# Two transformer stacks on one core: the products of ones behind the norms are left out

## The edit

The function `keep_busy` and its three calls (behind the residual products, ahead of the qk projection, ahead of the first kv projection of the second stack) are taken out. All else stays.

```diff
--- before.py
+++ after.py
@@ -580,11 +580,6 @@
                     pe.matmul(PS[:, bank, cols], lhs, SQ(nsq[0] - 1)[:, 0:width], start=(i == 0), stop=(i == n - 1))\
                         .then_inc(sem("sq_used"), 1)
 
-            def keep_busy(n):
-
-                for _ in range(n):
-                    pe.matmul(PS[:, 7, 0:P], ones[:], ones[:], start=True, stop=True)
-
             def residual_product(name, hi, lo, full, mean, **more):
 
 
@@ -601,9 +596,6 @@
                     nsq[0] += 8
                     pe.wait_ge(sem("sq_used"), nsq[0])
                     pe.matmul(PS[:, 5, r], ones[:], RSTD[:, r], start=True, stop=True).then_inc(sem("xsum"), 1)
-                if name != "g1out1":
-                    keep_busy(({True: 20, False: 15} if mean else {True: 20, False: 13})[full])
-
 
             pe.wait_ge(sem("cond"), 1)
             first_modulation()
@@ -650,7 +642,6 @@
                 if g == 5:
                     gate_columns()
 
-            keep_busy(18)
             linear("qk", *mx, each=("xc_lo", 0), behind=behind_qk)
 
             def gate_tile(h, b):
@@ -816,7 +807,6 @@
                 full = l == 0
                 if l == 0:
                     sum_squares(8, 5, slice(0, T), ones[:], T)
-                    keep_busy(20)
                 linear(f"kv{l}", *hx(True), each=("h_lo", 8 * (4 + 2 * l)))
                 r, n = rng(full), (T if full else CTX)
                 zp, wo = LIN[f"z{l}"], LIN[f"wo{l}"]
```

## The program it belongs to

```python
def reference(x, c, ctx, ...):
    x = first_block(x, c, ctx, ...)      # layer_norm(ALPHA * x + gate * mixer), then the same with the conv FFN
    return second_block(x, c_2, ctx_2, ...)   # x + gate * mixer(modulate(rms_norm(x))), then the same with the MLP

def rms_norm(x, g):
    xf = x.astype(jnp.float32)
    y = xf * lax.rsqrt(jnp.mean(xf * xf, axis=-1, keepdims=True) + EPS)
    return (y * g.astype(jnp.float32)).astype(x.dtype)
```

## Where the time went without the edit

| | before |
|---|---|
| median of 3 runs | 2576.35 us (2571.98 to 2581.91) |
| profiled execution | 2577.39 us, span 2575.7 us |
| TensorE (PE) busy | 2442.6 us, 95% |
| TensorE weight load (PEld) busy | 1956.4 us, 76% |
| VectorE (DVE) busy | 1620.5 us, 63% |
| ScalarE (ACT) busy | 1028.7 us, 40% |
| mean granted TensorE clock | 0.974 of full |

### One profiled run, no edit

One profiled execution on the slowest core, in us unless ns is written; L12 is line 12 of the kernel. 1 busy time (PEld: TensorE's weight loads), 2 busy tenths in 40 slices (PEclk: granted clock), 3 DMA queues, 4 the chain that ended last, 5 costly groups with the idle time before them and its releaser, 6 DMA issues. The chain is left out here.

```text
span 2575.7 us, 30970 instructions
## 1 busy us (share of the span) xinstructions
PE 2442.6 (95%) x12242; PEld 1956.4 (76%) x12242; DVE 1620.5 (63%) x2607; ACT 1028.7 (40%) x1561; POOL 30.7 (1%) x64
## 2 busy tenths in 40 slices
PE   7999999999999999998899998999999999878997
PEld 3878877866686888886668996666788888757997
DVE  7776665444476886766457675577765454576654
ACT  2322312255524322225445445465431232466543
POOL 0000000010000000000000000000000000000000
PEclk9999999999999999999999998999999999988999
DMA  8355444531341454342314652212345443222653
GB/s 320 104 206 195 163 147 164 215 144 68 145 178 53 157 176 159 136 155 81 111 50 137 186 186 83 77 50 66 109 146 196 155 172 123 78 78 87 197 179 116
DMA packets 95803, 357.16 MB, mean 139 GB/s; under 512 B 10969, under 2 KB 11353, under 8 KB 93353
## 3 DMA queue, kind: packets, MB, share of 16 engines
q1 hardware_dynamic: 93082, 339.37, 38.1%
q0 software_dynamic: 2576, 15.82, 1.7%
HBM read 349.90 MB, written 5.24 MB: 138 GB/s over the span
## 5 line engine op out<-in xcount | busy, mean ns | idle before, releaser
L1537 DVE TENSOR_TENSOR w_lo<-raw,w_hi 128x1024 fp32r<-128x1024 f32 (+1 forms) x456 | 543.4, 1209 | 353.7 <-ACT w_hi L1025 353.4
L1025 ACT ACTIVATE w_hi<-raw 128x1024 fp32r<-128x1024 f32 (+1 forms) x456 | 461.6, 1041 | 543.7 <-PE PS L526 531.6
L526 PE MATMUL PS<-h_hi,w_hi 128*128 128x512 f32 (+1 forms) x1528 | 525.7, 344 | 19.7 <-DVE h_lo L1646 8.8
L526 PE MATMUL PS<-h_hi,w_lo 128*128 128x512 f32 (+1 forms) x1528 | 522.8, 342 | 0.0
L526 PE MATMUL PS<-h_lo,w_hi 128*128 128x512 f32 (+1 forms) x1528 | 522.7, 342 | 0.0
L526 PEld LDWEIGHTS PS<-h_hi,w_hi 128*128 128x128 f32 x1528 | 289.0, 189 | 64.0 <-issue 13.2
L526 PEld LDWEIGHTS PS<-h_lo,w_hi 128*128 128x128 f32 x1528 | 289.2, 189 | 35.7 <-issue 0.2
L526 PEld LDWEIGHTS PS<-h_hi,w_lo 128*128 128x128 f32 x1528 | 289.1, 189 | 35.7
L526 PE MATMUL PS<-hid_lo,w_hi 128*128 128x512 f32 (+1 forms) x864 | 292.2, 338 | 0.0
L526 PE MATMUL PS<-hid_hi,w_hi 128*128 128x512 f32 (+1 forms) x864 | 292.2, 338 | 0.0
L526 PE MATMUL PS<-hid_hi,w_lo 128*128 128x512 f32 (+1 forms) x864 | 292.2, 338 | 0.0
(11 more groups left out here) (342 smaller groups left out, 3498.7 us busy)
## 6 DMA issues: line engine op xcount, KB each, us to landing
raw<-in_weights SPq DMA_DIRECT2D x434, 512.0 KB, 4.5
ada_ring<-in_ada SPq DMA_DIRECT2D x176, 512.0 KB, 3.7
raw<-in_weights SPq DMA_DIRECT2D x22, 384.0 KB, 4.0
qk<-in_ada SPq DMA_DIRECT2D x4, 1024.0 KB, 10.8
xv<-in_ada SPq DMA_DIRECT2D x4, 1024.0 KB, 12.8
m_hi<-h_spill POOLq DMA_DIRECT2D x4, 1024.0 KB, 7.8
wgt<-in_x SPq DMA_DIRECT2D x2, 1024.0 KB, 22.4
h_spill<-h_hi POOLq DMA_DIRECT2D x1, 2048.0 KB, 9.4
```

What stands on the lines that cost most here:

```text
L526: mm = pe.matmul(out, a, b, start=(k == 0 and i == 0), stop=(k == ph.k_tiles - 1 and i == 2))
L1025: act.activation(w_hi[:, s, 0:w], raw[:, s, 0:w], ACT.Copy).then_inc(sem("w_hi"), 1)
L1537: dve.tensor_tensor(w_lo[:, s, 0:w], raw[:, s, 0:w], w_hi[:, s, 0:w].bitcast(F32), ALU.subtract)\
```

## A guess before measuring

TensorE carries the span (95% busy), with VectorE and ScalarE chains bounding the norm gaps. Two gaps at 2.5, four at about 1 and qk near zero were summed to about 8 us, giving 2584 us, range 2574 to 2596.

## Timing with the edit

Run time stayed within half a per cent, up by 0.29%.

The changed kernel takes 2586.18 us (median of 16 runs, 2582.62 to 2592.22), the kernel before 2578.36 us (16 runs, 2571.98 to 2583.96). The ratio is 1.0029, interval 1.0019 to 1.0039: 7.8 us slower. The profiled execution took 2586.78 us, its span is 2585.1 us, 9.4 us longer than the profiled one of before, and its mean granted TensorE clock is 0.964 of full, against 0.974.

The account below looks back on a forecast made before the run.

Parts of the forecast that it names:

- two gaps at 2.5: Gaps behind the first mixer norm and second feed-forward layer's full-width norm: front products start at half clock, 2 to 3 us each.
- four at 1: Four remaining gaps: first products are paced by VectorE's operand slices, slow products partly hidden, 0.5 to 1.5 us lost each.
- the near-zero one: Ahead of the qk projection: filler ends about 314, operand is there about 312.3; removal frees at most 1.7 us, net near zero.
- The products of ones were off the path: In nine gaps the 161 unread products mostly fill waiting for VectorE's operand; after the first norm, 1.12 us remained before real work.
- When the clock falls and comes back: In unfilled gaps: clock falls to half about 1.3 us after the last product, returns only after about 6 us of further work.
- Where VectorE paces the products, half clock is partly hidden: In the remaining gaps VectorE's operand slices pace the first products, so slow products cost only 0.5 to 1.5 us each.
- Nothing lost at the two gaps where the clock fell in spite of the filler: After the 30 and 40 products at 1569 and 2199 us the clock fell even with filler, so removal loses nothing.
- The strongest way to the other side: Stuttering, VectorE-paced products keep the clock low; every gap costs 2.5 us, kernel about 2596 us; over 0.5% slower had chance 0.28.

## Review

### Why the prediction was right

The forecast was 2584 us, within 0.5% and a little slower, from a sum of about 8 us; measured were 2586.18 us and 7.8 us more than before. The mechanism was right. The closeness of the number is in part luck: the terms as written (two gaps at 2.5, four at 1) add to 9 us, not 8, and the same terms, with the near-zero one, as read from two traces of the changed kernel add to 6.3 and 4.2 us. What the times show beyond these, no run places. Times that name a gap are those of the kernel before. Point by point:

- **The products of ones were off the path.** Right. TensorE's busy time fell by 25.5 us in the traces, and its waits for VectorE's operand slices grew by 26 us. The span did not get shorter by it.
- **The main cause: at two gaps the products that follow run at half clock.** Right, and shown. Behind the first layer's mixer norm and its feed-forward norm, each operand slice makes twelve products ready (four tiles), and TensorE paces itself. With the gap idle the granted clock is at 0.50 when they start, they stand 0.43 us apart instead of 0.23, and the gap loses 2.39 and 2.38 us; 2.5 each had been forecast. With the products of ones left out in those two gaps alone the kernel took 2581.73 us, 4.5 us more than before (ratio 1.0022, interval 1.0011 to 1.0033), which is over half of the whole loss. A second trace of the changed kernel had 1.36 and 1.39 us.
- **When the clock falls and comes back.** Right in kind, not in size. The forecast had it fall about 1.3 us after the last product and come back after about 6 us of work. At the first of these gaps it fell 4.1 us after the last product ahead had ended (799.3 to 803.4 us) and 5.2 us in the second trace (796.5 to 801.7), and came back 5.4 and 3.0 us after the first product behind. That is why one trace lost 2.4 us there and the other 1.4.
- **Where VectorE paces the products, half clock is partly hidden.** Right, and more so than forecast. In the first gap itself, with the products behind it put in an order that takes three of them per operand slice, leaving the gap idle moved the later products by 0.01 us although the clock fell, and the kernel took 2581.53 us against 2582.55 with that gap filled.
- **Four of the remaining gaps at about 1 us each.** This is the mis-sized term. The prediction had these gaps paced by VectorE's slices. In the traces of the two runs of the changed kernel, the gap of the latent mixer norm had 0.84 and 0.51 us and that of the last MLP norm 0.99 and 0.78 (a run that kept the filler there had 1.03 as well, so that one may not be the change's), while the gaps at 1587 us (ahead of the second stack's first projection) and 1827 us (ahead of its first MLP) had nothing: at the former the first ten products take 4.66 us at half clock and 4.67 at full, and at the latter a trace that keeps the filler lost 1.58 us. That is under 2 us for the four instead of 4. Behind the latent mixer norm the filler had not held the clock either: in the trace of the kernel before it fell to half 2.0 us after the start of the first product there, and stayed so from 1370.4 to 1373.8 us.
- **Nothing lost at the two gaps where the clock fell in spite of the filler.** Right as a sum. (The falls were at 1575.2 and 2206.6 us; the forecast's 1575.6 and 2206.8 misread stretches of 1 us with a mean clock of 0.58 and 0.81, which are 0.16 and 0.63 us at full and the rest at half.) From 1560 to 1605 us the changed kernel's trace even gained 2.7 us and gave 2.6 back between 1640 and 1700 us. Around 2199 us it was 0.8 us faster than the trace before, but so were, by 0.9 to 1.6 us, three traces that keep the filler there; that gain is not shown to be the change's.
- **The projection ahead of which the filler stood in the way (qk).** Right: up to 1.7 us of gain and near zero in the end had been forecast. From the last product ahead of it to its first it took 2.72 us (311.03 to 313.75) instead of 4.17 (309.80 to 313.97), 1.45 us less, and by 340 us the net gain was 0.3 us; in the two later traces without the filler it was a loss of 0.1 us, with the clock at half from 313.5 to 317 us.
- **The strongest way to the other side**, that every gap would cost 2.5 us because products that stutter (three, then a wait for VectorE) never bring the clock back, did not happen. The clock did stay low for long at two such gaps of the changed kernel, from 1834.3 to 1844.5 us and from 2202.9 to 2216.6 us, and came back; the first lost 0.02 us, and the second, 0.8 us faster than the trace before, lies within what the traces with the filler show there (0 to 1.6 us faster). The stuttering products don't need the full clock.

What stays open: with the products of ones left out in the other seven gaps alone the kernel took 2578.58 us, 1.4 us more than before by the medians, ratio 1.0016, but the interval reaches from 1.0000 to 1.0033, with one run of 2598.70 us in it. The two parts add to 5.9 us by the medians, and the whole change is 8.0 us beside them; by the ratios they add to 1.0038 (1.0022 and 1.0016), and the whole is 1.0035. So the runs don't tell whether 2 us are missing, and the traces show no place for them: where neither kernel has a filler, single traces differ from the one before by 0.58 to 3.80 us (2216 to 2368 us) and by -7.7 to 1.8 us (340 to 797 us), with and without the change.

### What to carry to other kernels

Filling a gap of TensorE with products that nobody reads is worth what the clock costs to the work right behind the gap, and that is at most half of the time which that work spends at half clock, if TensorE itself paces it (here 2.4 us of 5.4, and 1.4 us of 3.0). So look first at what ends the idle time of the first products behind a gap: where they wait for another engine's slices with more slack than half clock takes, the filler can go at no cost (0.01 us here), and where a burst of ready work stands there, keep it. A lower mean clock in a profile is no measure of the loss.

### What the runs showed of the hardware

- The mean granted clock is a bad measure of the cost. From the profiled executions, (1 - 0.964) x 2585.1 = 93 us of full clock were withheld in the changed kernel and (1 - 0.974) x 2575.7 = 67 us before, 26 us more, and the span grew by 9.4 us. The rest fell into idle time and into products that waited anyway. The Trainium skill, page "TensorE: Matmul & The Clock Gate", section "HAM oscillation — how this bites in real kernels", takes the time at half clock times one half as the penalty; by that the change would have cost about 26 us, an estimate, and the traces do not agree.
- In these seven traces the clock's falls went with what was long before. In the trace before and in the three others that have the gap at 1364 us filled, the clock was at half during the sums of squares at 1562 us, which stand ahead of the next filler (1561.5 to 1568.3 us in the trace before). In all three traces with the gap at 1364 us idle it wasn't, and it fell at about 1650 us instead, in a stretch whose instructions are the same. Why, no run here shows. These two shifts are worth under 3 us each, and a single trace is not the cost of a change of this size.
